# Hybrid decoder step on one core: both gate/up passes of an expert pair ahead of both down passes, and a reordered DeltaNet head

### Which function is being tuned?

```python
def _l2norm(x):
    return x * lax.rsqrt(jnp.sum(x * x, axis=-1, keepdims=True) + EPS)
...
    qd = _l2norm(qd.reshape(Bn, L, DN_HEADS, DN_DK)) * (DN_DK ** -0.5)
    kd = _l2norm(kd.reshape(Bn, L, DN_HEADS, DN_DK))
...
    lower = jnp.where(strict, jnp.einsum('bnihd,bnjhd->bnhij', kb, k) * decay, 0.0)
    tmat = jax.lax.linalg.triangular_solve(lower + eye, jnp.broadcast_to(eye, lower.shape), left_side=True, lower=True)
...
    def block_ffn(args):
        xblk, e = args
        return (jax.nn.silu(xblk @ w_gate[e]) * (xblk @ w_up[e])) @ w_down[e]
    yb = lax.map(block_ffn, (xb, blk_e)).reshape(P, D)
```

### What does the change do?

- Experts: TensorE runs heavy gate, heavy up, light gate and up, and then the heavy and the light down, each down preceded by the turning of its own hidden rows and of the next pair's x for the same pass. The light gate and up get a bank of their own (l_ps), `gated` and `hid` a copy for each pass, and semaphores are split by pass. SyncE issues both gates and ups before both downs. Before the loop both x tiles are turned rather than one.
- DeltaNet: the square sums of k go to the second projection bank and those of q to the bank of the key products, with other waits ahead of them; z's first projection no longer waits for the sums of q, and v's second one waits for the sums of k in place of the first. The wait for the last projections' eviction in the levels goes behind the first matmuls of level 0. GpSimd makes masks 1 and 2 earlier, and VectorE scales the outputs of the head before one level later.

```diff
+        ssq_ps = [bankp[1][:, 0:NT + 1], x[2][:, 0, 0:NT + 1]]
...
-                    if j == 0 and i >= 2:
-                        pe.wait_ge(S["ssq_kept"], 2 * h + i - 1)
+                    if i == 2 and j == 1:
+                        pe.wait_ge(S["ssq_kept"], 2 * h + 1)
                     elif i:
...
                 def square_sums(h, w):
-                    pe.wait_ge(S["evac_act"], 12 * h + (7 if w else 4))
+                    if w:
+                        pe.wait_ge(S["U_ready"], 2 * h + 2)
+                    else:
+                        pe.wait_ge(S["evac_act"], 12 * h + 5)
                     pe.wait_ge(S["squared"], 2 * h + w + 1)
...
-                        mm = nc.tensor.matmul(bankp[0][0:n, t:t + 1], sqs[:, t * P:t * P + n], m.ones[:, 0:1],
+                        mm = nc.tensor.matmul(ssq_ps[w][0:n, t:t + 1], sqs[:, t * P:t * P + n], m.ones[:, 0:1],
...
                 def levels(h):
-                    if h:
-                        pe.wait_ge(S["o_added"], NC * h)
-                    pe.wait_ge(S["evac_act"], 12 * (h + 1))
...
+                        if lev == 0:
+                            pe.wait_ge(S["ssq_kept"], 2 * h + 2)
+                            if h:
+                                pe.wait_ge(S["o_added"], NC * h)
+                            pe.wait_ge(S["evac_act"], 12 * (h + 1))
...
-                            if lev == 2 and h:
-                                scale_o(h - 1)
                         elif lev == 3:
                             keep_keys_values(h, 2)
                             keep_keys_values(h, 3)
+                            if h:
+                                scale_o(h - 1)
...
                         masked(g, 0)
+                        masked(g, 1)
                         tap0(g, "v")
...
-                        masked(g, 1)
+                        masked(g, 2)
                     if h >= 0:
                         rstd_o(h)
                     if h + 1 < DNH:
-                        for lev in range(2, 5):
+                        for lev in range(3, 5):
                             masked(h + 1, lev)
...
+                load_expert(sp, m, 0, light, 1)
+                load_expert(sp, m, 1, light, 1)
                 load_expert(sp, m, 2, heavy, 0)
-                for w in range(3):
-                    load_expert(sp, m, w, light, 1)
+                load_expert(sp, m, 2, light, 1)
...
+                    sp.wait_ge(gate_done[0], i)
+                    load_expert(sp, m, 0, heavy, 0)
+                    sp.wait_ge(up_done[0], i)
+                    load_expert(sp, m, 1, heavy, 0)
+                    sp.wait_ge(gate_done[1], i)
+                    load_expert(sp, m, 0, light, 1)
+                    sp.wait_ge(up_done[1], i)
+                    load_expert(sp, m, 1, light, 1)
+                    sp.wait_ge(down_done[0], i * 2)
+                    load_expert(sp, m, 2, heavy, 0)
+                    sp.wait_ge(down_done[1], i * 2)
+                    load_expert(sp, m, 2, light, 1)
...
-                turn_x(0, 0)
-                turn_x(0, 1)
+                turn_x(0)
+                pe.wait_ge(x_landed[1], 16)
+                pe.wait_ge(xT_ready[0], 2)
+                turn_x(1)
                 with pe.Fori(0, n) as i:
...
-                    pe.wait_ge(x_landed[1], i * 16 + 16)
-                    turn_x(1, 0)
-                    pe.wait_ge(S["hid_ready"], b + 1)
-                    turn_hid()
-                    turn_x(1, 1)
-                    pe.wait_ge(S["hidT_ready"], b + 1)
+                    mm.then_inc(up_done[0], 1)
+
+                    pe.wait_ge(g_landed[1], i * 16 + 16)
+                    pe.wait_ge(u_landed[1], i * 16 + 16)
+                    pe.wait_ge(xT_ready[1], i * 2 + 2)
+                    pe.wait_ge(hid_ready[1], i + 1)
+                    for k in range(KD):
+                        for side, w, sem in ((low, wg[1], gate_done[1]), (high, wu[1], up_done[1])):
+                            mm = nc.tensor.matmul(l_ps[side, :], xT[:, 1, k, 0:LIGHT], w[:, k, :],
+                                                  start=(k == 0), stop=(k == KD - 1))
...
+                    pe.wait_ge(hid_ready[0], i + 2)
+                    turn_hid(0)
+                    pe.wait_ge(x_landed[0], i * 16 + 32)
+                    turn_x(0)
+                    pe.wait_ge(hidT_ready[0], i + 1)
                     pe.wait_ge(d_landed[0], i * 16 + 16)
...
+                    pe.wait_ge(hid_ready[1], i + 2)
+                    turn_hid(1)
+                    pe.wait_ge(x_landed[1], i * 16 + 32)
+                    pe.wait_ge(xT_ready[0], i * 2 + 4)
+                    turn_x(1)
+                    pe.wait_ge(hidT_ready[1], i + 1)
                     pe.wait_ge(d_landed[1], i * 16 + 16)
```

More of the change, by code:

```diff
@@ L1491, in keep_sums @@
                     dve.wait_ge(S["ssq_done"], 2 * h + w + 1)
-                    nc.vector.tensor_scalar(m.norm_s[:, w, h:h + 1], bankp[0][0:NB, NT:NT + 1], EPS, None, ALU.add)
+                    nc.vector.tensor_scalar(m.norm_s[:, w, h:h + 1], ssq_ps[w][0:NB, NT:NT + 1], EPS, None, ALU.add)
                     if w:
-                        nc.vector.tensor_scalar(nq[:, h % 2], bankp[0][:, 0:NT], EPS, EPS * DK, ALU.add, ALU.mult
+                        nc.vector.tensor_scalar(nq[:, h % 2], ssq_ps[w][:, 0:NT], EPS, EPS * DK, ALU.add, ALU.mult
                                                 ).then_inc(S["ssq_kept"], 1)
@@ L1498, in keep_sums @@
                         dve.wait_ge(S["root_ready"], h)
-                    nc.vector.tensor_scalar(nk, bankp[0][:, 0:NT], EPS, None, ALU.add).then_inc(S["ssq_kept"], 1)
+                    nc.vector.tensor_scalar(nk, ssq_ps[w][:, 0:NT], EPS, None, ALU.add).then_inc(S["ssq_kept"], 1)
                     dve.wait_ge(S["ssq_kept"], 2 * h + 1)
@@ L2533, in stage_experts @@
 def stage_experts(nc, m):
-    HEAVY_ROWS, LIGHT_ROWS = P, LIGHT
-    rows_of = (HEAVY_ROWS, LIGHT_ROWS)
+    rows_of = (P, LIGHT)
     with ExitStack() as ctx:
@@ L2544, in stage_experts @@
         xT = sb("xT", [P, 2, KD, P])
-        gated = sb("gated", [P, 512])
-        hid = sb("hid", [P, 512])
+        gated, hid = (sb(n, [P, 2, 512]) for n in ("gated", "hid"))
         hidT = sb("hidT", [P, 2, 4, P])
@@ L2550, in stage_experts @@
         x_ps = ctx.enter_context(nc.psum_tensor("ex_x_turned", [P, KD, P], F32))[:]
-        g_ps, u_ps = (ctx.enter_context(nc.psum_tensor("ex_ps_" + n, [P, 512], F32))[:] for n in "gu")
+        g_ps, u_ps, l_ps = (ctx.enter_context(nc.psum_tensor("ex_ps_" + n, [P, 512], F32))[:] for n in "gul")
         h_ps = ctx.enter_context(nc.psum_tensor("ex_h_turned", [P, 4, P], F32))[:]
         y_ps = ctx.enter_context(nc.psum_tensor("ex_y_ps", [P, 2, 512], F32))[:]
-        S = semaphores(nc, m, "ex", "gate_done up_done down_done x_turned xT_ready silu_done hid_ready hid_turned "
-                       "hidT_ready y_copied column_ready fetch_next all_stored x_padded")
+        S = semaphores(nc, m, "ex", "column_ready fetch_next all_stored padded")
         g_landed, u_landed, d_landed = m.expert_landed
-        x_landed, y_stored = ([semaphore(nc, m, f"ex_{n}{p}") for p in range(2)] for n in ("x_landed", "y_stored"))
+        x_landed, y_stored, x_turned, xT_ready, gate_done, up_done, silu_done, hid_ready, hid_turned, hidT_ready, \
+            down_done, y_copied = ([semaphore(nc, m, f"ex_{n}{p}") for p in range(2)] for n in
+                                   ("x_landed", "y_stored", "x_turned", "xT_ready", "gate_done", "up_done", "silu_done",
+                                    "hid_ready", "hid_turned", "hidT_ready", "down_done", "y_copied"))
         low, high = slice(0, LIGHT), slice(LIGHT, 2 * LIGHT)
@@ L2571, in _ @@
                 n = pairs(CE.SP)
-                sp.sem_inc(S["gate_done"], 2)
-                sp.sem_inc(S["up_done"], 2)
-                sp.sem_inc(S["down_done"], 3)
                 sp.wait_ge(x_landed[0], 16)
@@ L2579, in _ @@
                 heavy, light = expert_of(0, 0), expert_of(0, 1)
+                load_expert(sp, m, 0, light, 1)
+                load_expert(sp, m, 1, light, 1)
                 load_expert(sp, m, 2, heavy, 0)
-                for w in range(3):
-                    load_expert(sp, m, w, light, 1)
+                load_expert(sp, m, 2, light, 1)
                 with sp.Fori(1, n) as i:
[L2584 to L2590, removed]
+                    heavy, light = expert_of(i, 0), expert_of(i, 1)
+                    sp.wait_ge(gate_done[0], i)
[10 more added lines that the diff above has]
+                    load_expert(sp, m, 2, light, 1)
             @block.gpsimd
@@ L2608, in _ @@
                     for p in range(2):
-                        b = i * 2 + p
-                        pool.wait_ge(S["x_turned"], b * 2 + 2)
+                        pool.wait_ge(x_turned[p], i * 2 + 2)
```

(92 more changed lines are left out.)

### What did one profiled run look like?

The page is one execution under the profiler, slowest core; times in us unless marked ns, Lnnn a source line. Parts: engine busy times, 40 slices in busy tenths (PEclk is TensorE's granted clock), DMA queues, the critical chain, the costliest instruction groups (busy, mean ns, idle before and its releaser), DMA issues. The chain is left out here.

```text
span 2982.2 us, 37650 instructions
## 1 busy us (share of the span) xinstructions
PE 2743.2 (92%) x15145; PEld 1840.0 (62%) x15145; DVE 941.7 (32%) x2001; ACT 562.4 (19%) x1312; POOL 395.1 (13%) x438
## 2 busy tenths in 40 slices
PE   7999999999899999999998879999996699999993
PEld 3555677677576777777676768888653344444441
DVE  3444344344333434444334331221124211111113
ACT  2121222122222222222222231111000011111110
POOL 3111211111211112112111200000000000000002
PEclk8999999999999999999998599999998799999997
DMA  6113111312010111011011356640210799999995
GB/s 233 36 52 108 37 59 45 97 57 75 22 29 3 28 31 30 1 30 31 1 31 31 116 160 212 212 149 23 89 63 29 304 413 382 384 383 380 385 383 205
DMA packets 162502, 398.08 MB, mean 133 GB/s; under 512 B 11579, under 2 KB 102971, under 8 KB 150019
## 3 DMA queue, kind: packets, MB, share of 16 engines
q1 hardware_dynamic: 147842, 361.14, 33.3%
q0 software_dynamic: 6176, 21.83, 2.0%
q10 hardware_dynamic: 8336, 13.03, 1.2%
HBM read 323.02 MB, written 73.14 MB: 133 GB/s over the span
## 5 line engine op out<-in xcount | busy, mean ns | idle before, releaser
L483 PE MATMUL at_p<-ring,hT 128*128 128x512 f32 x1152 | 540.3, 616 | 1.1 <-PEq L2801 1.1
L1063 PE MATMUL dn_p<-hT,ring 128*128 128x344 f32 x1536 | 497.9, 470 | 21.0 <-DVE dn_nq L1494 18.6
L483 PEld LDWEIGHTS at_p<-ring,hT 128*128 128x128 f32 x1152 | 304.7, 274 | 167.8 <-issue 91.1
L1063 PEld LDWEIGHTS dn_p<-hT,ring 128*128 128x128 f32 x1536 | 288.5, 198 | 148.9 <-DVE dn_nq L1494 20.0
L2001 PE MATMUL mx_prod<-hT,ring 128*128 128x256 f32 (+1 forms) x1024 | 233.3, 381 | 3.0 <-PEq L2801 3.0
L2001 PEld LDWEIGHTS mx_prod<-hT,ring 128*128 128x128 f32 x1024 | 194.4, 190 | 31.1 <-issue 3.1
L2713 DVE TENSOR_TENSOR ex_hid<-ex_ps_u,ex_gated 128x512 f32<-128x512 f32 (+1 forms) x32 | 22.2, 692 | 507.4 <-PE ex_ps_u L2648 272.7
L2001 PE MATMUL mx_prod<-oBT,ring 128*128 128x256 f32 (+1 forms) x512 | 119.5, 387 | 12.7 <-DMA ring<-in_w_out_b 12.7
L2660 PE MATMUL ex_y_ps<-ring,ex_hidT 128*128 128x512 f32 x256 | 114.1, 598 | 6.6 <-DVE ex_hidT L2716 6.6
L1671 POOL TENSOR_SCALAR ring<-ring,conv_w 128x1024 f32<-128x1024 f32 x24 | 69.5, 2897 | 365.9 <-ACT ring L1303 365.9
L2644 PE MATMUL ex_ps_g<-ring,ex_xT 128*128 128x512 f32 x256 | 115.7, 605 | 0.9 <-DVE ex_xT L2700 0.9
(11 more groups left out here) (452 smaller groups left out, 3577.9 us busy)
## 6 DMA issues: line engine op xcount, KB each, us to landing
ring<-in_w_e_gate SPq DMA_DIRECT2D x32, 2048.0 KB, 12.0
ring<-in_w_e_up SPq DMA_DIRECT2D x32, 2048.0 KB, 15.6
ring<-in_w_e_down SPq DMA_DIRECT2D x32, 2048.0 KB, 14.2
y_scratch<-tails SPq DMA_DIRECT2D x16, 2048.0 KB, 8.0
ring<-in_w_in SPq DMA_DIRECT2D x13, 2048.0 KB, 13.9
ring<-in_w_in SPq DMA_DIRECT2D x32, 512.0 KB, 7.0
mx_w_a<-in_w_out_a SPq DMA_DIRECT2D x32, 256.0 KB, 2.7
y_scratch<-ex_y ACTq DMA_DIRECT2D x16, 512.0 KB, 8.4
```

What stands on the lines that cost most here:

```text
L483: mm = nc.tensor.matmul(bank, perm_tokens(m.hT, g, t, k), weights[:, k, :], start=(k == 0), stop=(k == KD - 1))
L1063: mm = nc.tensor.matmul(bankp[j][:, 0:C3], weights[:, k, WPOS[part], :], m.hT[:, k, j * C3:(j + 1) * C3], start=(k == 0), stop=(k == KD - 1))
```

### What were the times without the change?

| what | value |
|---|---|
| time, median of 3 runs | 2978.53 us (2971.84 to 2982.14) |
| profiled execution: its time, its span | 2983.92 us, 2982.2 us |
| TensorE busy over the span | 2743.2 us, 92% |
| VectorE, ScalarE, GpSimd busy | 941.7, 562.4, 395.1 us |
| DMA over the span | 398.08 MB, mean 133 GB/s |
| mean granted TensorE clock | 0.949 of full speed |

### What did the forecast say?

TensorE was taken to set the pace in both stages. Experts 25 us off, less charges of 3 and 2, gives 20; with DeltaNet's 18 that is 38 us off 2978.5, or 2940 us, range 2924 to 2962.

### What happened to the run time?

Faster: a run takes 3.0% less time than it did.

The changed kernel takes 2886.94 us (median of four runs, 2885.03 to 2888.38) against 2978.17 us: ratio 0.9695, 95% interval 0.9683 to 0.9708, so 91.2 us faster, more than twice the 38 us that were forecast.

The account below looks back on a forecast made before the run.

Parts of the forecast that it names:

- 29.5 us at most: DeltaNet stage: waits for the sums of q (18.6 us) and k (2.4 us) go, and part of 8.5 us on masks.
- The discount for waits that move into the levels: DeltaNet levels: TensorE, arriving earlier, will wait there for VectorE or GpSimd, so 18 us counted of 29.5 us at most.
- counted 25 of 26.8 us: Experts stage: of TensorE's waits for hidden rows (20.2 us) and their turned copy (6.6 us), 25 us come off.
- 3 us were added: Before the experts loop: turning both x tiles waits for a second gather behind the first; 3 us added.
- 2 us were added: Experts loads: must come some 5% faster with DMA 0.98 busy at 389 GB/s; expected just to keep up, 2 us charged.
- The other side: DMA full at 389 GB/s, waits return for weights, DeltaNet waits move into the levels: near 2990 us; slower given 0.05.

### Why was the prediction right in direction and too small by more than half?

The main cause of the 91.2 us (2978.17 to 2886.94): TensorE's short stalls, 29.5 us of them in the DeltaNet stage and 26.8 us in the experts stage, cost more than their own length: 56.3 us of idle time stood in the rows of those waits, and the two stages gained 55.1 and 39.8 us. In the DeltaNet stage the stalls on the square sums also halved TensorE's clock for the work behind them. In the experts stage the stalls also broke the overlap of neighbouring matmuls. The rows of idle time show neither.

**DeltaNet: counted 18 us of "29.5 us at most"; it gave 55.1 us in the stage.** The bound was the step that failed: it added up the idle times of three waits (18.6 us for the sums of q, 2.4 us for those of k, 8.5 us on a mask) and took the work between them as fixed. In seven of eight heads the stall of 2.61 us made the granted clock fall to 0.50 (1.2 GHz), and the ten matmul instructions behind it took 5.8 us in place of 3.06 us: 7 times 2.7 is 19 us that no wait row lists. In the first head, where the wait was only 0.31 us, the sixteen instructions behind it lost another 1.7 us at a granted clock of 0.57 to 0.58. That is 20.7 of the 24.6 us by which TensorE's busy time in the stage fell; the other 3.9 us were not traced to a place. The run that shows the clock to be the cause put matmuls of no use into the stall: the clock stayed at 1.00 and the kernel before became 17.6 us faster, although the projection behind the stall began no sooner after the square sums. Two more runs agree. With nothing but the wait put back the changed kernel became 31.5 us slower, 18.6 us of stall and 13.4 us of half clock by its trace. With the square sums in other banks, the wait for the last eviction moved and no other part of the change, the kernel before became 47.5 us faster. The term that was missing is worth 13 to 21 us here, depending on how soon the clock came back.

The Trainium skill, page "TensorE: Matmul & The Clock Gate", section "HAM oscillation — how this bites in real kernels", describes this in a kernel whose TensorE waits for a load between bursts: the clock is cut again and each burst starts cold. This trace agrees for a wait on VectorE, at 0.71 within the stall and 0.50 behind it.

**The discount for waits that move into the levels: not seen.** The prediction cut 29.5 us to 18 because TensorE, arriving earlier, would wait for VectorE or GpSimd there. With the banks alone the wait on the mask stayed at 8.6 us, and 4.2 us of waits at the start of the levels, for which the profile names no cause, were gone too; the likely reason, not tested by itself, is that the code then waits for the last eviction only behind the first matmuls of level 0. In the changed kernel TensorE's idle time in the stage is 30.5 us smaller, which is more than the three waits' 29.5 us, so nothing of them came back elsewhere. Only the gains of the two parts overlap: the masks alone saved 10.4 us, and on top of the banks 4 us of stage time.

**Experts: counted 25 of 26.8 us; it gave 38.0 us alone, 39.8 us in the stage.** The mechanism was right, the term mis-sized: the rows of idle time do not hold all of a broken stream. In the kernel before, the stretch from the first transpose of a pass to its down, heavy pass:

```profile
2616.18 0.60 PE L2626 MATMUL ex_x_turned<-ident,ex_x 128*128 128x128 f32 x4
2617.21 0.75 PE L2631 MATMUL ex_h_turned<-ident,ex_hid 128*128 128x128 f32 x4 [0.44 <-DVE ex_hid L2713]
2617.80 0.61 PE L2626 MATMUL ex_x_turned<-ident,ex_x 128*128 128x128 f32 x4
2618.82 7.13 PE L2660 MATMUL ex_y_ps<-ring,ex_hidT 128*128 128x512 f32 x16 [0.41 <-DVE ex_hidT L2716]
```

and the light pass of the same pair:

```profile
2632.90 0.71 PE L2626 MATMUL ex_x_turned<-ident,ex_x 128*128 128x128 f32 x4
2634.44 0.75 PE L2631 MATMUL ex_h_turned<-ident,ex_hid 128*128 128x128 f32 x4 [0.83 <-DVE ex_hid L2713]
2635.02 0.61 PE L2626 MATMUL ex_x_turned<-ident,ex_x 128*128 128x128 f32 x4
2635.78 3.65 PE L2686 MATMUL ex_y_ps<-ring,ex_hidT 128*64 128x512 f32 x16
```

After the change, the same twelve transposes of the heavy and then of the light pass:

```profile
2343.43 0.75 PE L2640 MATMUL ex_h_turned<-ident,ex_hid 128*128 128x128 f32 x4
2344.01 1.06 PE L2635 MATMUL ex_x_turned<-ident,ex_x 128*128 128x128 f32 x8
2344.96 7.13 PE L2681 MATMUL ex_y_ps<-ring,ex_hidT 128*128 128x512 f32 x16
...
2351.93 0.63 PE L2640 MATMUL ex_h_turned<-ident,ex_hid 128*128 128x128 f32 x4
2352.40 1.06 PE L2635 MATMUL ex_x_turned<-ident,ex_x 128*128 128x128 f32 x8
2353.39 3.65 PE L2696 MATMUL ex_y_ps<-ring,ex_hidT 128*64 128x512 f32 x16
```

Read by starts, from the first transpose to the down, that is 2.64 us before and 1.53 us after; for the light pass 2.88 and 1.46 us. A pair gains 2.53 us, 40.5 us over 16 pairs, and the period of a pair falls from 37.0 to 34.5 us. Of the 2.53 us, 1.68 us stood in the rows as idle (0.44, 0.41 and 0.83). Another 0.14 us was idle in a gap that has no row. The last 0.71 us was counted as busy: the same 24 transposes take 3.70 us of busy time in pieces and 2.99 us in a stream (the profile models the ends of matmuls, so this split is rougher than the 2.53 us), where each begins before the one ahead of it has ended. The Trainium skill, "TensorE: Matmul & The Clock Gate", section "Step-by-step: what each phase is for", says the same of matmuls in a stream, that the drain of one overlaps the filling of the next; the 3.70 and 2.99 us agree.

**Charges that were not due.** For turning both x tiles ahead of the loop 3 us were added: the stretch from the first transpose to the first gate grew by 1.75 us (2.81 to 4.56), and the first gate was 1.15 us shorter, having more of its work at full clock (8.66 to 7.51). For the loads 2 us were added, on the ground that the DMA was 0.98 busy at 389 GB/s; that it would just keep up was judged rightly, from a window with 413 GB/s, though no row shows the reason given, that more was queued there. It moved 421 GB/s when TensorE asked for it, and TensorE waited for no weights.

**The other side** was a DMA that is full at 389 GB/s and levels that give the time back, near 2990 us. Neither happened; a busy share of 0.98 was no ceiling, as the 413 GB/s of one window of the kernel before had shown.

### What carries over to other kernels?

On the engine that sets the pace, a wait row gave the least that a stall cost: look at the granted clock and at the length of the same matmuls behind the stall, and price the stall from start to start against a place where the same instructions run in a stream. A result that goes through another engine's queue should not stand in the bank that the next long burst needs; give it another bank, so that the wait comes where the burst is over. If a stall can't be removed, independent matmuls in its place may pay for themselves.

### What did the runs show of the hardware?

- Matmuls of no use made the kernel faster: 80 more instructions, 17.6 us less.
- The price of one and the same stall varies. In the kernel before, the ten matmul instructions behind it took about 5.8 us in each of the seven heads; with only the experts stage changed, in the same DeltaNet code, they took 4.54 to 5.75 us, and the DeltaNet stage 872.9 us in place of 879.5.
- The length of the wait alone did not decide whether the clock fell. Behind the first head's wait of 0.31 us, which follows 1.97 us of one-column square sums, the kernel before was granted 0.58 and 0.57 (846 to 850 us) and took 6.59 us for sixteen instructions; with only the experts stage changed, the same wait in the same code left the clock at 1.00 and they took 4.89 us. What else decides, no run here separates.
- A shorter stall, of 1.48 us on a mask in the levels, left the granted clock at 1.00 in the kernel before (15 us window around it; ahead of it TensorE ran 128x128 and 64x64 matmuls without a gap).
- Loads, stores and gathers together went on at 421 GB/s for 350 us of the experts stage, with TensorE busy throughout and a clock of 1.00:

```profile
2350.00:2700.00 350.00, 350.00 (x1225) 154.85 (x1225) 46.75 (x83) 49.10 (x71) 23.28 (x42) 1.00 1.01 421
```
